# A backbone block on eight cores: x plus positions kept in a scratch for the output stage

**Profiler page.** The page is one execution under the profiler, slowest core; times in us unless marked ns, Lnnn a source line. Parts: engine busy times, 40 slices in busy tenths (PEclk is TensorE's granted clock), DMA queues, the critical chain, the costliest instruction groups (busy, mean ns, idle before and its releaser), DMA issues.

```text
span 1062.8 us, 14724 instructions; the slowest of 8 cores (1055.6 to 1062.8 us)
## 1 busy us (share of the span) xinstructions
PE 973.6 (92%) x4983; PEld 469.9 (44%) x5070; DVE 550.3 (52%) x754; ACT 496.5 (47%) x679; POOL 161.6 (15%) x166
## 2 busy tenths in 40 slices
PE   2588798999999889998999999999999999999996
PEld 0233433444444434443444444444444444444685
DVE  5588765777887787635467742124212421223224
ACT  3375464988898898712534453003310331023211
POOL 4001110533552300105160010000000000000000
PEclk9589999999999999999999999999999999999998
DMA  9973003344435212692426989902020102002202
GB/s 228 186 215 80 4 13 54 61 72 73 73 61 94 46 30 46 95 235 89 164 99 116 203 175 162 211 5 80 1 80 1 70 10 80 1 2 78 80 2 80
DMA packets 23098, 91.75 MB, mean 86 GB/s; under 512 B 2545, under 2 KB 7282, under 8 KB 15986
## 3 DMA queue, kind: packets, MB, share of 16 engines
q0 software_dynamic: 12960, 45.09, 26.3%
q1 hardware_dynamic: 10066, 45.71, 12.3%
HBM read 119.11 MB, written 16.78 MB: 128 GB/s over the span
## 4 chain that ended last, share of the span: by engine, by line
PE 79%; DVE 7%; issue 6%; DMA 5%; ACT 2%; POOL 1%; DVEq 0%; SPq 0%; ACTq 0%; POOLq 0%
PE bank L634 21%; PE bank L617 21%; PE bank L534 5%; PE bank L592 4%; PE bank L562 4%; PE bank L515 4%; PE bank L579 3%; PE bank L430 3%; DMA wma<-wma 3%; PE bank L411 3%; PE bank L500 3%; PE bank L442 2%; PE bank L523 2%; DMA xb<-x 1%; DVE tm L1239 1%
## 5 line engine op out<-in xcount | busy, mean ns | idle before, releaser
L634 PE MATMUL bank<-hid,w_s 128*128 128x512 bf16 (+1 forms) x1265 | 221.7, 336 | 0.8
L617 PE MATMUL bank<-hT,w_s 128*128 128x512 bf16 x1003 | 221.0, 379 | 1.1
L634 PEld LDWEIGHTS bank<-hid,w_s 128*128 128x128 bf16 x1280 | 125.2, 98 | 96.7
L617 PEld LDWEIGHTS bank<-hT,w_s 128*128 128x128 bf16 x1024 | 100.2, 98 | 122.2 <-issue 2.3
L915 ACT ACTIVATE hid<-bank 128x512 bf16<-128x512 f32 x128 | 76.3, 596 | 133.3 <-PE bank L617 133.2
L1276 DVE TENSOR_TENSOR hid<-hid 128x512 bf16<-128x512 bf16 x128 | 53.6, 425 | 141.4 <-ACT hid L915 141.3
L1496 POOL TENSOR_SCALAR dg<-identf_s,vecs 128x128 bf16<-128x128 f32 x32 | 72.2, 2266 | 40.1 <-PE bank L442 32.5
L515 PE MATMUL bank<-hT,wg_s 128*128 128x512 bf16 x249 | 60.8, 387 | 5.3 <-ACT g2b L865 3.9
L592 PE MATMUL bank<-mg,wout_s 128*128 128x512 bf16 x251 | 58.0, 386 | 5.7 <-DVE xp L1251 4.3
L562 PE MATMUL bank<-hT,wg_s 128*128 128x512 bf16 x250 | 55.7, 379 | 2.3 <-ACT g L881 2.1
L430 PE MATMUL bank<-hT,wx 128*128 128x512 bf16 x250 | 57.4, 379 | 0.3
(11 more groups left out here) (165 smaller groups left out, 1247.1 us busy)
## 6 DMA issues: line engine op xcount, KB each, us to landing
w_s<-w POOLq DMA_DIRECT2D x16, 1024.0 KB, 28.8
xb<-x SPq DMA_DIRECT2D x8, 1024.0 KB, 11.8
wmb_s<-wmb POOLq DMA_DIRECT2D x16, 512.0 KB, 6.4
xp<-x SPq DMA_DIRECT2D x8, 1024.0 KB, 9.7
x_scr<-xp SPq DMA_DIRECT2D x8, 1024.0 KB, 9.6
wma<-wma POOLq DMA_DIRECT2D x4, 1024.0 KB, 20.3
x2a<-x_scr SPq DMA_DIRECT2D x4, 1024.0 KB, 6.7
x2b<-x_scr SPq DMA_DIRECT2D x4, 1024.0 KB, 9.2
```

The lines of the kernel that those rows point to most:

```text
L617: ins = e.matmul(banks[W1B[i % 4]][:], lhsT=w1[:, ff, k, :], rhs=hT[:, b, k, :], start=k == 0, stop=k == 7)
L634: ins = e.matmul(banks[W2B[i % 3]][:, 0:cs.stop - cs.start], lhsT=w2[:, j, f, :], rhs=hid[:, f, cs], start=f == 0, stop=f == 31)
```

**Starting point.**

- time, median of 3 runs: 1064.63 us (1064.29 to 1064.67)
- profiled execution: its time, its span: 1064.39 us, 1062.8 us (core 4, the slowest)
- spans of cores 0 to 7: 1062.5, 1060.1, 1061.1, 1060.5, 1062.8, 1061.5, 1055.6, 1057.7 us
- busy share of PE, DVE, ACT, POOL: 92%, 52%, 47%, 15%
- POOL L1457, positions added to `xp`: x32, 37.9 us busy
- longest DVE L1262 addition in the output of block 0: core 4: 4.41 us, core 5: 1.85 us

**Task.**

```python
x = x + grid_pos_embed(n_lat, x.dtype)[None]              # (8, 2048, 1024)
h_lat = modulate(rms_norm(x, g_mix[i]), sh1, sc1)
ux_l, uy_l, uf_l, ug_l = split_in_cols(h_lat @ w_in[i])
...                                                       # conv, two gated scans, 2-D DFT
x = x + gt1 * branch_merge(y_lru_l, uy_l, uf_l, ug_l, w_lru_out[i], w_f_out[i], w_out[i])
x = x + gt2 * sq_relu_mlp(modulate(rms_norm(x, g_mlp[i]), sh2, sc2), w1[i], w2[i])
return rms_norm(x, g_final)
```

**Patch.** The first norm stores `xb[2]` and `xb[3]`, after the positions are added, to a scratch in four stores of 1 MB. The normalisation of each half waits for its store. The output stage loads `xp[0]` and `xp[1]` from the scratch, DVE's residual waits for the load, and GpSimd adds positions for blocks 2 and 3 alone.

```diff
--- before.py
+++ after.py
@@ -72,6 +72,7 @@
     identf_d = din("identf", [128, 128], F32)
     out_d = nc.dram_tensor("out", [4, 128, 8, 512], F32, kind="ExternalOutput").ap()
     x1_d = nc.dram_tensor("x1_scr", [4, 128, 8, 512], F32, kind="Internal").ap()
+    xq_d = nc.dram_tensor("xpos_scr", [2, 128, 8, 512], F32, kind="Internal").ap()
 
     banks = [nc.alloc_psum_tensor("bank%d" % i, [128, 512], F32) for i in range(8)]
     base = (nc._sbuf_addr_for_side("left") + 63) // 64 * 64
@@ -242,6 +243,7 @@
     pe_g2, a_g2, pe_fo, v_t2 = sem("pe_g2"), sem("a_g2"), sem("pe_fo"), sem("v_t2")
     pe_uy, a_uy, pe_mm, v_mm = sem("pe_uy"), sem("a_uy"), sem("pe_mm"), sem("v_mm")
     v_hv2 = sem("v_hv2")
+    d_xq = d_x[0:2]
     pe_g1, a_g1, pe_l, v_tm, v_mg = sem("pe_g1"), sem("a_g1"), sem("pe_l"), sem("v_tm"), sem("v_mg")
     p_xp, pe_o, v_x1, a_sq2, v_acc2 = sem("p_xp"), sem("pe_o"), sem("v_x1"), sem("a_sq2"), sem("v_acc2")
     pe_s2, a_rt2, a_rs2, v_xn2, a_h2 = sem("pe_s2"), sem("a_rt2"), sem("a_rs2"), sem("v_xn2"), sem("a_h2")
@@ -315,6 +317,10 @@
         e.dma_start(out=fcm[:], in_=fc_d).then_inc(d_four, 16)
         e.dma_start(out=alt[:], in_=alt_d).then_inc(d_four, 16)
         e.dma_start(out=midrow[:], in_=midrow_d).then_inc(d_four, 16)
+        for b in range(2):
+            for i in range(2):
+                e.wait_ge(v_add, 5 + 2 * b + i)
+                e.dma_start(out=xq_d[b][:, 4 * i:4 * i + 4, :], in_=xb[2 + b][:, 4 * i:4 * i + 4, :]).then_inc(d_xq[b][i], 16)
         e.wait_ge(a_h, AH1[3])
         e.wait_ge(v_hm, 10)
         e.dma_start(out=ctab[:], in_=ct_d.rearrange("a p k n -> p a k n")).then_inc(d_tab[0], 16)
@@ -337,7 +343,7 @@
                     e.wait_ge(d_x1s[0], 32)
                 if b == 3:
                     e.wait_ge(v_mg, 16)
-                e.dma_start(out=xp[b][:, 4 * i:4 * i + 4, :], in_=x_d[b][:, 4 * i:4 * i + 4, :]).then_inc(d_xp[b], 16)
+                e.dma_start(out=xp[b][:, 4 * i:4 * i + 4, :], in_=(xq_d if b < 2 else x_d)[b][:, 4 * i:4 * i + 4, :]).then_inc(d_xp[b], 16)
 
         load_residual(0)
         load_residual(1)
@@ -1111,6 +1117,8 @@
                 e.wait_ge(v_add, 2 * n + 2)
             for i in range(5):
                 k0, k1 = XN[i], XN[i + 1]
+                if n in (2, 3) and k0 in (0, 4):
+                    e.wait_ge(d_xq[n - 2][k0 // 4], 32)
                 rb = bass.AP(r, 0, [[512, 128], [0, k1 - k0], [1, w]])
                 e.tensor_tensor(out=xx[:, k0:k1, :], in0=xx[:, k0:k1, :], in1=rb, op=ALU.mult).then_inc(v_xn, 1)
 
@@ -1247,7 +1255,10 @@
             for j in range(8):
                 i = 8 * b + j
                 e.wait_ge(pe_o, i + 1)
-                e.wait_ge(p_xp, i + 1)
+                if b >= 2:
+                    e.wait_ge(p_xp, i - 15)
+                elif j == 0:
+                    e.wait_ge(d_xp[b], 32)
                 e.scalar_tensor_tensor(out=xp[b][:, j, :], in0=banks[2 + i % 2][:], scalar=hv[:, HGT1 + j:HGT1 + j + 1],
                                        in1=xp[b][:, j, :], op0=ALU.mult, op1=ALU.add).then_inc(v_x1, 1)
                 if j >= 2:
@@ -1570,7 +1581,7 @@
             for i in range(2):
                 e.dma_start(out=w1[:, 8 * b + 4 * i:8 * b + 4 * i + 4, :, :], in_=w1_d[2 * b + i]).then_inc(d_w1[2 * b + i], 16)
 
-        for b in range(4):
+        for b in range(2, 4):
             e.wait_ge(d_xp[b], 32)
             add_pos(xp[b], b)
             if b == 3:
```

**Outcome.** The edit cost 0.64% of the run time.

The time rose from 1064.78 us (median of 6 runs, 1064.29 to 1066.34) to 1072.36 us; the ratio of the comparable runs is 1.0064, 95% interval [1.0048, 1.0080], that is 6.8 us more (0.0064 x 1064.8). The profiled execution took 1070.68 us and its slowest core 2 a span of 1069.1 us.

A forecast was written before the change was run, and what follows sets the result against it. The prediction took DVE and PE alternating to bound the first norm, and PE the output stage. It summed 1064.6 + 3.5 (waits in the norm) - 1.3 (output stage) = 1066.8 us, range 1062.9 to 1070.0.

The forecast's parts named there:

- That DVE would be held up in the norm, and not by block 1's stores: First norm: DVE stands some 3 us, up to 5, for block 0's second half; block 1's stores have until 85 us.
- The queue's order: SyncE's queue in the first norm: the four 1 MB stores follow in order behind the loads of block 1 and context.
- The landing times: First norm: context lands at 67.6 us, block 0's stored halves at about 71.5 and 75.5, the second wanted at about 72.6.
- the term of +3.5 us: First norm: DVE's wait for the stores puts off PE's start by about as much, +3.5 us.
- The gain in the output stage: Output stage: core 4 gains its 2.6 us stall and a little clock, but the slowest core gets only 1.3 us.
- The chance of slower over 0.2% and the range: Whole kernel: slower by over 0.2% had chance 0.51, within 0.2% 0.37, faster 0.12; range 1062.9 to 1070.0 us.
- The strongest way to the other side: First norm: stores overlap with the queue's loads, land before 72.6 us, nothing waits; time about 1062.5 us; no separate chance given.

The follow-up runs named there:

- front alone: Stores and the norm's waits kept, output stage as in the kernel before (x loaded, GpSimd adds all four blocks' positions): 1069.54 us beside 1065.86 us, ratio 1.0034.

**Why the prediction missed: two steps of the sum.**

The main cause of the measured 6.8 us is that the normalisation of block 0 writes over the tile that is being stored, so DVE must stand until each store has landed. DVE waited 3.74 and 2.15 us on the slowest core, and the first gate matmul came at 121.8 us on the median core instead of 114.8. With the same stores at the same time, but out of a tile that nothing overwrites, it came at 115.8 us. With the stores and waits alone, and the output stage's instructions as before, it came at 120.0 us and the kernel took 1069.54 us beside 1065.86 us, ratio 1.0034 [1.0013, 1.0055].

**That DVE would be held up in the norm, and not by block 1's stores: right.** The forecast put the wait at block 0's two halves, with block 1 free; the traces show waits at these two places and none at block 1.

**The queue's order: right in kind.** The forecast let the stores follow the loads ahead of them. With the context's load of 1 MB moved behind the two stores of block 0, the waits fell from 3.5 to 5.9 us a core to 1.3 to 2.9 us, and the time to 1066.38 us, ratio 1.0011 [0.9988, 1.0035]. The Trainium skill, "DMA: Bandwidth & Descriptors", section "Queues, rings and completion order", says that on each DMA engine descriptors are consumed in ring order; by that rule, what matters is what the queue holds when the store is issued, and this run agrees in its direction. In size it gives less than a whole load: on the slowest core of that run the stores took 13.7 and 13.9 us from issue to DVE's start behind them, and 15.4 and 17.0 us on that of the full change.

**The landing times, the step that failed first.** The forecast let the two halves land at 71.5 and 75.5 us, from a context load that lands at 67.6 us and 3.9 us for each store, and took +3.5 us for it. DVE could start behind them only at 75.3 and 79.9 us on the slowest core, and at 73.4 to 75.7 and 77.7 to 80.4 us over the eight cores. Both sizes were too small. The first store took 5.0 us behind the context on the slowest core (3.7 to 5.0 over all) and the second 4.6 us (4.2 to 4.8), where the spacing of loads, 3.9 us, had been taken for a store's. And the context landed at 70.3 us (50.94 + 19.4), and at 69.2 to 70.9 us over the cores; the forecast's 67.6 us, from the core that the profile page showed, was the earliest of the eight before (67.6 to 69.5). That the stores hold this load up is not shown: in this trace block 0 came 1.2 us later than before ahead of any store, and with the stores and waits alone the context landed at 68.3 us on the median core, as before (68.4). Thus the term of +3.5 us measured +5.7 us on the median core and +6.3 us between the slowest cores, 5.9 us of the latter in the two waits. With the stores and waits alone the first gate matmul came 5.3 us later than before (120.0 and 114.8), and some 4 us later than in a second trace of the kernel before (116.0).

**The gain in the output stage, the second step that failed.** The forecast took 1.3 us off the slowest core, for a stall of 2.6 us and a little clock that GpSimd's additions cost on core 4. The stall did go. A DVE addition of over 3.9 us stood on 9 of 24 traced cores that still had the additions of blocks 0 and 1 and on none of the 8 after the change (it can come back at the additions that are left: with the context's load moved it stood on 2 of 8 cores under those of blocks 2 and 3), and the slowest core's output stage fell from 150.4 to 147.7 us. But the median core's did not fall (146.2 and 146.9 us), and with that part of the change alone the kernel took 1067.9 us beside 1065.86 us, ratio 1.0015 [0.9993, 1.0037]: no gain is shown, and one of 1.3 us (a ratio of 0.9988) lies outside. What the removal gives on the cores with the stall is partly lost elsewhere. The stall, with a clock of 0.57 behind it from 496 to 500 us, had cost the slowest core 4.4 us (150.4 against the 146.0 us of cores without it). After the change the granted clock was 0.59 to 0.63 over the 4 us behind PE's pause in the last block's gate projection on 4 of 8 cores, the slowest among them, and these cores took 147.7 us where the others took 146.0: 1.7 us each. With GpSimd's additions in place this happened on 0 of 24 traced cores, over all kernels without the additions of blocks 0 and 1 on 16 of 38. With the additions the pause was 1.85 to 2.08 us, without them 1.97 to 2.38 us. That the missing additions go with the lower clock is shown by these counts; why the pause grows by 0.1 to 0.3 us, and whether its length is what lowers the clock, is not.

**The chance of slower over 0.2% and the range.** Slower had the largest chance, and it was slower; the range ended at 1070.0 us and the median was 1072.36 (1070.78 without the run that is left out). Two terms missed the same way: 2.2 us in front and, if the gain is taken as none, 1.3 behind are 3.5 us of the 4.0 to 5.6 between 1066.8 and the time. The rest is not assigned: the stage from the first gates to the first `lru_out`, which no line of the change touches, differed by 0.5 us on the median and 1.6 us between the slowest cores (of which 1.15 us is a wait of PE for the gate projection's weights, seen on 2 of 8 cores before and on 5 after), and the slowest of eight cores was a different one in most runs. The full change (1.0064) and its front alone (1.0034) are 0.3% apart, with overlapping intervals, so the size of the loss is known to some 2 us only.

**The strongest way to the other side,** stores that land before they are wanted, did not occur on any core: the shortest total wait was 3.5 us.

**What to carry to other kernels.**

A store out of a tile that is soon overwritten in place is a wait on the compute path; price it from the issue of the store through everything its queue still holds to its landing, from the latest core and not from the one on the page, and do not take the spacing of loads for a store's: here a store took 3.7 to 5.0 us behind the transfer ahead of it where loads had stood 3.9 us apart. If such a store is wanted, put loads that nobody needs yet behind it (with 1 MB of them moved the ratio was 1.0011 instead of 1.0064), or store from a tile that stays (first gate matmul at 115.8 us instead of 121.8). Taking idle-looking work off GpSimd is worth something only where the slowest core is held up by it, so look at every core, not at the one on the page.

**What the runs showed of the hardware.**

A DVE addition with two inputs in SBUF can be held off by several GpSimd instructions in a row. On core 5 of the kernel that has the stores and waits but still all of GpSimd's additions, the timeline has GpSimd's 16 additions, the DVE addition in their shadow, and what it did to PE:

```profile
478.10 17.84 POOL L1465 TENSOR_TENSOR xp<-xp,pos 128x512 f32<-128x512 f32 x16 [30.98 <-DMA xp<-x]
```

```profile
491.30 5.18 DVE L1270 TENSOR_TENSOR acc<-acc,sq 128x512 f32<-128x512 f32 x1
...
496.41 0.74 DVE L1259 SCALAR_TENSOR_TENSOR xp<-bank,hv,xp 128x512 f32<-128x512 f32 x1
...
497.30 7.03 PE L598 MATMUL bank<-mg,wout_s 128*128 128x512 bf16 x24 [3.38 <-DVE xp L1259]
```

The DVE addition, 0.68 us by itself, began at 491.30 and ended at 496.48, 0.5 us after the last of GpSimd's (478.10 + 17.84 = 495.94): about four of them, at 1.1 us each, went ahead of it (an estimate from these durations). On the cores without such a stall GpSimd's 16 additions for blocks 0 and 1 took 18.8 to 19.8 us and no DVE addition over 1.9 us. The signature held at the additions for blocks 2 and 3: 17.8 us for GpSimd's 16 on the two cores with DVE additions of 5.5 and 6.3 us, 19.2 to 20.6 us on all others. The Trainium skill, "SBUF — State Buffer", section "SBUF: two separate sides", says that the two engines contend for one port pair under an exclusive lock, held for a whole instruction. The trace agrees that they exclude each other, but the loser here lost several rounds, not one; on other cores, with the same program, its additions took at most 1.9 us, room for one.

In the kernel that has only the output stage's part of the change, pauses of PE of the same 2.14 us were followed by 4 us at a granted clock of 0.57 and 0.63 on cores 7 and 4 and of 1.00 on cores 1, 2 and 3. Cores 4 and 7 took 148.2 us in the output stage and core 1, with the clock at 1.00 to the end of it, 146.5: 1.7 us. Where the pause was 1.85 to 1.87 us, as on most cores with GpSimd's additions, it stayed at 1.00. Apart from that, the cores 0 to 3 or two of them showed a granted clock of 0.81 for some 12 us at the same time in five of the eight traces, at a cost of 2.0 to 2.4 us in one output stage (148.5 and 148.9 us against 146.5).
